# A fused transformer layer on eight cores: whole first loads, the last output columns in two groups, two store queues

## What was changed

The first loads become fewer: the own tile in one load instead of two, key blocks 0 and 1 in one load instead of two. ScalarE splits both halves of the own tile first. The filler products of ones go from 18 to 26 ahead of the first block, and from 7, 4 and 1 to one alone before block 2. In the own tile's blocks the products with the weights' high part come first for both banks, and TensorE waits for the weights' low part only ahead of the third kind. At the end the last 512 output columns of the last hidden block go into two other banks of 256 columns, one group after the other; what the seven hidden blocks before put into their bank is added to `h` ahead. The columns are then handled in pieces of 512, 256 and 256, the sum of the squares of the first two pieces enters the root as its bias, and the store is cut at column 640, its second part issued by ScalarE on its own queue.

```diff
-KEY_LOADS = ((0, 1), (1, 2), (2, 4), (4, 6), (6, 8))
+KEY_LOADS = ((0, 2), (2, 4), (4, 6), (6, 8))
-ONES_BEFORE = {1: 7, 2: 4, 3: 1}
+ONES_BEFORE = {2: 1}
+PIECES = slice(0, 512), slice(512, 768), slice(768, D)
+DVE_COLS = 640
+        LAST_BANK = (0, 1)
# sync: loads and the store
+            sp.dma_start(own_x[:, :], xt_in[0, :, :]).then_inc(own_loaded, 16)
             for i, (lo, hi) in enumerate(KEY_LOADS):
-                if i < 2:
-                    sp.dma_start(own_x[:, HALVES[i]], xt_in[0, :, HALVES[i]]).then_inc(own_loaded[i], 16)
                 sp.dma_start(w_raw[:, lo * KEY_COLS:hi * KEY_COLS], wk_in[:, lo * KEY_COLS:hi * KEY_COLS]).then_inc(wk_loaded[i], 16)
...
-            for c in range(2):
-                sp.wait_ge(out_ready[c], 1)
-                sp.dma_start(out[:, c * 512:(c + 1) * 512], h[:, c * 512:(c + 1) * 512]).then_inc(out_stored, 16)
+            sp.wait_ge(out_ready[0], 1)
+            sp.dma_start(out[:, 0:DVE_COLS], h[:, 0:DVE_COLS]).then_inc(out_stored, 16)
# scalar: start
+            for i in range(2):
+                own_hi_of(i)
             for i, (lo, hi) in enumerate(KEY_LOADS):
-                if i < 2:
-                    own_hi_of(i)
                 act.wait_ge(gains_loaded, 16)
# scalar: end
-            for c in range(2):
-                act.wait_ge(h_ready, 4 + c + 1)
-                last = A.activation(yc[:, c * 512:(c + 1) * 512], h[:, c * 512:(c + 1) * 512], ACT.Square,
-                                    accum_out=stat[:, 12 + c:13 + c])
-            last.then_inc(final_sq, 1)
+            for i, c in enumerate(PIECES):
+                act.wait_ge(h_ready, 5 + i + 1)
+                last = A.activation(yc[:, c], h[:, c], ACT.Square, accum_out=stat[:, 12 + i:13 + i])
+                if i == 1:
+                    last.then_inc(final_sq, 1)
+            chain.done(last)
             act.wait_ge(final_sum, 1)
-            rsqrt(stat[:, 14:15], stat[:, 14:15], D).then_inc(final_rstd, 1)
+            chain.done(A.activation(stat[:, 14:15], stat[:, 14:15], ACT.Ln, scale=1.0 / D, bias=stat[:, 15:16]))
+            A.activation(stat[:, 14:15], stat[:, 14:15], ACT.Exp, scale=-0.5).then_inc(final_rstd, 1)
...
-            copy(h[:, 512:D], yc[:, D + 512:2 * D], stat[:, 14:15]).then_inc(out_ready[1], 1)
+            copy(h[:, DVE_COLS:D], yc[:, D + DVE_COLS:2 * D], stat[:, 14:15]).then_inc(out_ready[1], 1)
+            act.wait_ge(out_ready[1], 1)
+            act.dma_start(out[:, DVE_COLS:D], h[:, DVE_COLS:D]).then_inc(out_stored, 16)
# vector: end
-            for c in range(2):
-                s = slice(c * 512, (c + 1) * 512)
-                dve.wait_ge(down_done, 2 * (NBLK - 1) + c + 1)
-                V.tensor_tensor(h[:, s], h[:, s], ps[:, DOWN_BANK[c], :], ALU.add).then_inc(h_ready, 1)
...
-            dve.wait_ge(final_sq, 1)
-            V.tensor_tensor(stat[:, 14:15], stat[:, 12:13], stat[:, 13:14], ALU.add).then_inc(final_sum, 1)
+            dve.wait_ge(down_done, 2 * (NBLK - 1))
+            V.tensor_tensor(h[:, 512:D], h[:, 512:D], ps[:, DOWN_BANK[1], :], ALU.add).then_inc(h_ready, 1)
+            dve.wait_ge(h_ready, 5)
+            for i, c in enumerate(PIECES):
+                if i == 2:
+                    dve.wait_ge(final_sq, 1)
+                    chain.done(V.tensor_tensor(stat[:, 15:16], stat[:, 12:13], stat[:, 13:14], ALU.add))
+                    V.tensor_scalar(stat[:, 15:16], stat[:, 15:16], 1.0 / D, EPS, ALU.mult, ALU.add).then_inc(final_sum, 1)
+                dve.wait_ge(down_done, 2 * (NBLK - 1) + i + 1)
+                V.tensor_tensor(h[:, c], h[:, c], ps[:, (DOWN_BANK[0], *LAST_BANK)[i], 0:c.stop - c.start], ALU.add).then_inc(h_ready, 1)
+                with_gain(i)          # yc = h * gfin for this piece
...
-            V.tensor_scalar(h[:, 0:512], yc[:, D:D + 512], stat[:, 14:15], None, ALU.mult).then_inc(out_ready[0], 1)
+            V.tensor_scalar(h[:, 0:DVE_COLS], yc[:, D:D + DVE_COLS], stat[:, 14:15], None, ALU.mult).then_inc(out_ready[0], 1)
# tensor: keys(n, kts), start, end
+                    places = ((n % 3, slice(0, KEY_A)), (3 + n % 3, slice(KEY_A, KEY_COLS)))
                     if n == 0:
                         products_of_ones(ONES_BEFORE.get(kt, 0))
                         pe.wait_ge(wk_hi_ready, kt + 1)
+                        for x, begins in ((hi, kt == 0), (lo, False)):
+                            for bank, c in places:
+                                T.matmul(ps[:, bank, 0:c.stop - c.start], x[:, t], w_h[:, c], start=begins, stop=False)
                         pe.wait_ge(wk_lo_ready, kt + 1)
+                        for bank, c in places:
+                            last = T.matmul(ps[:, bank, 0:c.stop - c.start], hi[:, t], w_l[:, c], start=False, stop=kt == KT - 1)
+                        continue
...
             pe.wait_ge(fills, 1)
-            products_of_ones(18)
+            products_of_ones(26)
...
+            def last_columns(u, hi, lo):
+                for half in range(2):
+                    for kt in range(HALF_KT):
+                        t, c = slice(kt * P, (kt + 1) * P), slice(kt * HB + half * HB // 2, kt * HB + (half + 1) * HB // 2)
+                        last = three(ps[:, LAST_BANK[half], 0:HB // 2], hi[:, t], lo[:, t], hi_of(u)[:, c], lo_of(u)[:, c],
+                                     kt == 0, kt == HALF_KT - 1)
+                    last.then_inc(down_done, 1)
             def down(b):
...
+                    if b == NBLK - 1 and c == 1:
+                        last_columns(u, a1_hi[:, s], a1_lo[:, s])
+                        continue
-                    part(ps[:, DOWN_BANK[c], :], u, a1_hi[:, s], a1_lo[:, s], range(HALF_KT), b == 0, b == NBLK - 1).then_inc(down_done, 1)
+                    part(ps[:, DOWN_BANK[c], :], u, a1_hi[:, s], a1_lo[:, s], range(HALF_KT), b == 0, b == NBLK - 1 - c).then_inc(down_done, 1)
```

More of the change, by code:

```diff
@@ L291, in build @@
         w_loaded = [sem(f"w_loaded{s}") for s in range(RAW_SLOTS + sum(more for _, more in RAW_JOIN))]
-        own_loaded = [sem(f"own_loaded{i}") for i in range(2)]
+        own_loaded = sem("own_loaded")
         xt_loaded = [sem(f"xt_loaded{s}") for s in range(XT_SLOTS)]
@@ L662, in own_hi_of @@
             def own_hi_of(i):
-                act.wait_ge(own_loaded[i], 16)
+                act.wait_ge(own_loaded, 16)
                 copy(a0_hi[:, HALVES[i]], own_x[:, HALVES[i]]).then_inc(xt_hi_ready if i else own_half_hi, 1)
@@ L1010, in _ @@
                     hidden_of(b + 1)
-            for c in range(2):
-                act.wait_ge(h_ready, 4 + c + 1)
-                last = A.activation(yc[:, c * 512:(c + 1) * 512], h[:, c * 512:(c + 1) * 512], ACT.Square,
-                                    accum_out=stat[:, 12 + c:13 + c])
-            last.then_inc(final_sq, 1)
+            for i, c in enumerate(PIECES):
[4 more added lines that the diff above has]
+            chain.done(last)
             act.wait_ge(final_sum, 1)
-            rsqrt(stat[:, 14:15], stat[:, 14:15], D).then_inc(final_rstd, 1)
+            chain.done(A.activation(stat[:, 14:15], stat[:, 14:15], ACT.Ln, scale=1.0 / D, bias=stat[:, 15:16]))
+            A.activation(stat[:, 14:15], stat[:, 14:15], ACT.Exp, scale=-0.5).then_inc(final_rstd, 1)
             act.wait_ge(final_rstd, 1)
-            act.wait_ge(gained, 2)
-            copy(h[:, 512:D], yc[:, D + 512:2 * D], stat[:, 14:15]).then_inc(out_ready[1], 1)
+            act.wait_ge(gained, 3)
+            copy(h[:, DVE_COLS:D], yc[:, D + DVE_COLS:2 * D], stat[:, 14:15]).then_inc(out_ready[1], 1)
+            act.wait_ge(out_ready[1], 1)
+            act.dma_start(out[:, DVE_COLS:D], h[:, DVE_COLS:D]).then_inc(out_stored, 16)
         @block.vector
@@ L1474, in _, with with_gain @@
             dve.wait_ge(gfin_loaded, 16)
-            for c in range(2):
-                s = slice(c * 512, (c + 1) * 512)
-                dve.wait_ge(down_done, 2 * (NBLK - 1) + c + 1)
-                V.tensor_tensor(h[:, s], h[:, s], ps[:, DOWN_BANK[c], :], ALU.add).then_inc(h_ready, 1)
-                dve.wait_ge(h_ready, 4 + c + 1)
-                V.tensor_tensor(yc[:, D + c * 512:D + (c + 1) * 512], h[:, s], gfin[:, s], ALU.mult).then_inc(gained, 1)
-            dve.wait_ge(final_sq, 1)
-            V.tensor_tensor(stat[:, 14:15], stat[:, 12:13], stat[:, 13:14], ALU.add).then_inc(final_sum, 1)
+            def with_gain(i):
+                c = PIECES[i]
+                dve.wait_ge(h_ready, 5 + i + 1)
+                V.tensor_tensor(yc[:, D + c.start:D + c.stop], h[:, c], gfin[:, c], ALU.mult).then_inc(gained, 1)
+            dve.wait_ge(down_done, 2 * (NBLK - 1))
[9 more added lines that the diff above has]
+                with_gain(i)
             dve.wait_ge(final_rstd, 1)
-            dve.wait_ge(gained, 1)
-            V.tensor_scalar(h[:, 0:512], yc[:, D:D + 512], stat[:, 14:15], None, ALU.mult).then_inc(out_ready[0], 1)
+            dve.wait_ge(gained, 3)
```

(12 more changed lines are left out.)

## What the kernel has to compute

```python
def rmsnorm(x, g):
    y = x * lax.rsqrt(jnp.mean(x * x, axis=-1, keepdims=True) + EPS)
    return y * g

# token mixer: one projection, its key columns are 256 (gla) + 16 (gate rank) + 256 (retention)
proj = rmsnorm(x, norm_mix_g) @ w_in          # (1024, 1024) @ (1024, ...)
...
h = h + jnp.square(jax.nn.relu(rmsnorm(h, norm_ffn_g) @ ffn_w1)) @ ffn_w2   # 1024 -> 4096 -> 1024
return rmsnorm(h, final_norm_g)
```

## The kernel as it stood

| what | value |
|---|---|
| time, median of 3 runs | 346.86 us (345.59 to 347.76) |
| the profiled execution's own time | 348.59 us |
| its span on the slowest core (core 7) | 346.8 us |
| spans of cores 0 to 7 | 344.9, 342.4, 342.4, 344.8, 343.1, 342.6, 343.5, 346.8 us |
| mean granted TensorE clock, cores 0 to 7 | 0.994, 0.999, 0.996, 0.990, 0.995, 0.995, 0.999, 0.985 |
| TensorE busy on core 7 | 335.7 us (97% of the span) |
| VectorE, ScalarE busy on core 7 | 259.8 us (75%), 233.4 us (67%) |
| HBM read | 78.59 MB, 228 GB/s over the span |

### Its profile

The page is one execution under the profiler, slowest core; times in us unless marked ns, Lnnn a source line. Parts: engine busy times, 40 slices in busy tenths (PEclk is TensorE's granted clock), DMA queues, the critical chain, the costliest instruction groups (busy, mean ns, idle before and its releaser), DMA issues.

```text
span 346.8 us, 4909 instructions; the slowest of 8 cores (342.4 to 346.8 us)
## 1 busy us (share of the span) xinstructions
PE 335.7 (97%) x1892; PEld 288.4 (83%) x1892; DVE 259.8 (75%) x324; ACT 233.4 (67%) x332; POOL 9.7 (3%) x11
## 2 busy tenths in 40 slices
PE   8599999999999999999999999999999999999993
PEld 8598989998788888889998888877788888888882
DVE  1524799789869973988989477687888997897743
ACT  3548797778277635665967295757689977797713
POOL 0000000000000005500000000000000000000000
PEclk9699999999999999999999999999999999999997
DMA  7997998335930003249699959938999999999401
GB/s 163 300 313 227 311 289 270 126 121 161 317 130 0 3 0 121 89 163 328 249 314 312 346 201 309 347 136 285 314 315 353 335 346 343 330 346 335 154 1 60
DMA packets 13671, 79.43 MB, mean 229 GB/s; under 512 B 1648, under 2 KB 2000, under 8 KB 5584
## 3 DMA queue, kind: packets, MB, share of 16 engines
q1 hardware_dynamic: 13504, 79.10, 68.8%
q10 hardware_dynamic: 144, 0.02, 0.0%
HBM read 78.59 MB, written 0.52 MB: 228 GB/s over the span
## 4 chain that ended last, share of the span: by engine, by line
PE 94%; DMA 3%; ACT 1%; DVE 0%; issue 0%; SPq 0%; DVEq 0%; ACTq 0%
PE ps L1497 28%; PE ps L1499 28%; PE ps L1498 28%; PE ps L1676 3%; DMA w_raw<-wk_in 3%; PE ps L1708 2%; PE ps L1569 1%; PE ps L1548 1%; PE ps L1517 1%; PE ps L1716 1%; PE ps L1738 1%; PE ps L1565 0%; PE ps L1729 0%; PE ps L1540 0%; SPq L569 0%
## 5 line engine op out<-in xcount | busy, mean ns | idle before, releaser
L638 ACT ACTIVATE w_parts<-w_raw 128x2048 fp32r<-128x2048 f32 x40 | 75.6, 1908 | 0.1
L1497 PE MATMUL ps<-w_parts,a_hi 128*128 128x512 f32 (+2 forms) x144 | 57.2, 397 | 3.7 <-DVE w_parts L1173 3.5
L1049 DVE TENSOR_TENSOR w_parts<-w_raw,w_parts 128x2048 fp32r<-128x2048 f32 x24 | 54.7, 2287 | 7.1 <-ACT w_parts L638 7.0
L1498 PE MATMUL ps<-w_parts,a_hi 128*128 128x512 f32 (+2 forms) x136 | 52.7, 387 | 0.0
L638 ACT ACTIVATE w_hi<-w_raw 128x2048 fp32r<-128x2048 f32 x22 | 41.6, 1910 | 2.5 <-DMA w_raw<-w_in 2.5
L1498 PE MATMUL ps<-w_raw_lo,a_hi 128*128 128x512 f32 x96 | 37.6, 392 | 0.0
L1499 PE MATMUL ps<-w_parts,own_x_lo 128*128 128x512 f32 (+1 forms) x96 | 36.9, 384 | 0.0
L1497 PEld LDWEIGHTS ps<-w_parts,a_hi 128*128 128x128 f32 x144 | 27.9, 194 | 9.7 <-ACT w_parts L638 3.7
L1497 PE MATMUL ps<-w_hi,a_hi 128*128 128x512 f32 x88 | 35.3, 401 | 0.2
L1049 DVE TENSOR_TENSOR w_raw_lo<-w_raw,w_parts 128x2048 fp32r<-128x2048 f32 x15 | 33.8, 2285 | 1.5 <-ACT w_parts L638 1.5
L1497 PE MATMUL ps<-w_parts,xt_hi 128*128 128x272 f32 x112 | 33.7, 301 | 0.0
(11 more groups left out here) (235 smaller groups left out, 718.8 us busy)
## 6 DMA issues: line engine op xcount, KB each, us to landing
w_raw<-w_in SPq DMA_DIRECT2D x62, 1024.0 KB, 11.7
xt_raw<-xt_in SPq DMA_DIRECT2D x7, 512.0 KB, 6.9
xr_raw<-xr_in SPq DMA_DIRECT2D x7, 512.0 KB, 8.5
w_raw<-wk_in SPq DMA_DIRECT2D x3, 528.0 KB, 10.2
mem_raw<-mem_in SPq DMA_DIRECT2D x1, 1024.0 KB, 4.8
w_raw<-wk_in SPq DMA_DIRECT2D x2, 264.0 KB, 6.5
own_x<-xt_in SPq DMA_DIRECT2D x2, 256.0 KB, 4.9
h<-x_in SPq DMA_DIRECT2D x1, 512.0 KB, 11.1
```

The lines of the kernel that those rows point to most:

```text
L638: return A.activation(dst, src, ACT.Copy, scale=scale)
L1049: V.tensor_tensor(lo_of(u), raw_of(u), hi_of(u).bitcast(F32), ALU.subtract).then_inc(w_lo_ready, 1)
L1497: T.matmul(dst, a_hi, b_hi, start=start, stop=False)
L1498: T.matmul(dst, a_hi, b_lo, start=False, stop=False)
```

## On the chip

New time over old: 0.9969, so close to no change.

The changed kernel takes 345.66 us (median), the kernel before 346.68 us in the same comparison: ratio 0.9969, 95% interval [0.9954, 0.9984]. That is 0.31% or 1.1 us faster, where 3.6 us was forecast and 343.3 us with a range of 341.2 to 346.0 us was written. (A few executions of either kernel in which one die was disturbed are left out of the ratios.) In every execution listed the time is the slowest core's span plus about 1.8 us.

A forecast was written before the change was run, and what follows sets the result against it. TensorE, busy for 97% of the span, was taken as the bound, with gaps only at the start and end. 346.9 us less 2.5 at the start and 1.1 at the end gave 343.3 us, range 341.2 to 346.0.

The forecast's parts named there:

- the end of the kernel gets shorter on every core: End chain from last add to stores: halved last columns, no VectorE detour for the sum, second queue; 1.1 us on every core.
- the 0.8 us put on these steps: Kernel's end: about 0.3 us off the add, 0.3 us off the square, 0.2 us from the sum's detour over VectorE.
- the second store queue: Kernel's end: two stores took 0.82 us to issue on one queue; using a second queue saves 0.3 us.
- the 256-column products cost nothing: Last products at the kernel's end: 256-column products add no time, as such ones pass at 0.12 us each.
- 2.5 us of the 4.4 us between the slowest and the fastest core can be won at the start: Start: spans 346.8 and 342.4 us differ by 4.4; slowest core gains 2.5, as one of eight may still fall.
- the fillers run to 9.8 us, leave 0.5 to 2 us, and so keep the clock on most cores: Start: 26 fillers at 0.34 us run to about 9.8 us; TensorE's gap shrinks from 3.50 to 0.5 to 2 us.
- the way to a longer time: Start: whole loads land later, wait 4 us, more cores lose the clock, 2 us more: 347.8 us; no separate chance given.
- key blocks 0 and 1 land about as late as block 1 did: First loads: the same bytes precede key block 1, so it arrives about as late as before, 11.29 us at core 7's ScalarE.
- nothing is won on the early cores: Start of core 1: no gain, as it waits for the load of tile 1 and of key blocks 4 to 7.
- the products with the high parts may go one VectorE pass earlier: Own tile's first products at the start: those with the high parts can begin one VectorE pass, 0.77 us, earlier.

## Looking back

### Why the prediction was too large

Main cause of the measured outcome: the new start helps the cores whose first loads land early, but on the cores whose loads land late TensorE still stands idle behind the fillers (the products of ones that keep it busy until the first key block is there), its clock falls to 1.2 GHz, and those cores set the time. With six more products of ones ahead of the first block, and nothing else changed, the clock stayed at 1.00 on all eight profiled cores and the ratio to the kernel before went from 0.9969 to 0.9942, 0.9 us. A forecast of 3.6 us less stands against 1.1 us. Of the 2.5 us between them some 0.5 us are missing at the end of the kernel, about 0.9 us at the start are the clock, and about 1.1 us are what subtraction leaves, an estimate; a spread of the cores that was taken 2 us too wide would explain them, and no run tests that by itself. The measured 345.66 us lies inside the stated range, near its upper end; the sum behind the forecast does not lead there.

- **That the end of the kernel gets shorter on every core** was right, its size was not: 1.1 us was forecast, 0.6 us came (5.95 to 5.35 us from the last add to the end, mean of eight cores; 5.42 us with the new end alone). From the rows of core 7 before and core 3 after: add to square start 0.72 to 0.45 us, square start to root start 0.95 to 0.54 us, so 0.68 us of the 0.8 us put on these steps. The term that failed is the second store queue, 0.3 us in the forecast: from the first store's issue to the end the traces show 3.20 us before and 3.21 us after (means of eight cores). With both stores put back on one queue the time from the last add to the end was 5.29 us. The 640-column scaling also costs 0.08 us ahead of the first issue (0.51 to 0.59 us). The Trainium skill's page "DMA: Bandwidth & Descriptors", section "Issuing engines are not separate DMA queues", says that transfers started from different engines run on the same 16 DMA engines and that starting them on several engines saves only the time to issue them. The trace agrees that no more than this is saved, and here even that time (0.33 us) came back as a longer landing (2.5 and 2.7 us instead of 2.2 and 2.3).
- **That the 256-column products cost nothing** was right to 0.06 us: from the first 512-column add to the last add it is 2.77 us on core 3 after (335.50 to 338.27 us) and 2.71 us on core 7 before (338.16 to 340.87 us). The adds of the last two groups are 1.42 us apart (336.85 and 338.27 us) for twelve products, 0.12 us each.
- **That 2.5 us of the 4.4 us between the slowest and the fastest core can be won at the start** failed at its base. The 4.4 us are those of one profiled execution, whose own time was 348.59 us, above the highest of the three timed runs (347.76). In 32 executions of the kernel before, beside the experiments, the medians are 344.35 us for the slowest and 341.95 us for the fastest core: 2.4 us. The forecast took from a median of 346.9 us a gap that the median does not have. Nor is the gap the clock's alone: with six more products of ones, and the clock at 1.00 on all profiled cores, the medians are still 2.0 us apart (342.5 and 340.5 us), and the slowest cores are those whose first blocks land late.
- **That the fillers run to 9.8 us, leave 0.5 to 2 us, and so keep the clock on most cores** failed on the cores that count. The pace of 0.34 us for each filler is the mean over the 18 of the kernel before (6.25 us on core 7), the slow first ones included, and the added ones ran faster (three and a half fillers in each us from 2 to 5 us, six from 6 to 8 us): on core 3 of the profiled execution the 26 took 8.04 us and ended at 9.03 us, the first two key blocks came to ScalarE at 10.56 us, the wait was 2.40 us, and the clock was 0.50 from 12 to 15 us. On cores 4 and 6 the fillers ended at 8.78 and 8.98 us, the waits were 2.24 and 2.10 us, and the clock fell likewise. The fall cost 0.86 us on core 3 (4.98 us from the first product to the start of the next tile, against 4.12 us on core 0, whose clock held behind a wait of 0.86 us). By the mean clock of the cores it became more frequent with the change: 2.0 cores per execution at 0.994 or less against 1.3 before. This is half of what the forecast named as the way to a longer time, that whole first loads make more cores lose the clock; the time did not grow, since those late cores still began the next tile earlier (15.96 to 16.42 us, against 17.07 to 19.07 us on the three fallen cores before). The Trainium skill's page "TensorE: Matmul & The Clock Gate", section "HAM oscillation — how this bites in real kernels", describes TensorE falling to its lower clock over a wait for loads, so that the next work starts slow. The trace agrees in the fall, not in its moment: the first products behind the wait still ran at 1.00, and 0.50 was granted from 0.4 to 0.8 us after they began (cores 4, 3 and 6).
- **That key blocks 0 and 1 land about as late as block 1 did** was right on the late cores (10.2 to 10.6 us after on cores 3, 4 and 6; 10.35, 10.47 and 11.29 us before on cores 0, 3 and 7) and too cautious on the early ones (8.1 to 8.7 us, against 9.1 to 9.6).
- **That nothing is won on the early cores** was wrong too, but the metric hides it: core 1 began tile 1, the tile behind its own, at 14.01 instead of 14.72 us, and with the new start alone the fastest core's median span fell by 1.1 us, the slowest core's by 0.4 us.
- **That the products with the high parts may go one VectorE pass earlier** was right in what it does. With the old order put back in the changed kernel the ratio was 1.0014, and in the profiled execution the clock fell on four cores; from the arrival of the first blocks at ScalarE to tile 1 it took 6.87 to 7.08 us there, against 5.81 to 5.96 us on the fallen cores with the new order, and about 5.5 against 5.00 to 5.41 us on early cores. Its worth lies mostly in the shorter wait.

What stays open: the ratios of the new end alone (0.9974), of the new start alone (0.9975) and of both (0.9969) have intervals of about 0.2% to either side, so the shares are read from the traces (0.6 us for the end, the rest for the start) and not from the times. The 0.9 us of the six more products of ones is a difference of two ratios whose intervals overlap a little, and a comparison on one chip gives the same size; that the clock held is plain from the count (1 of 10 executions with a core at 0.994 or less, against 18 of 19). Which length of wait brings the clock down is not shown. Whether whole or split first loads are better is not decided: split in the changed kernel they gave 0.9959 [0.9938, 0.9981], with the clock at 1.00 on all profiled cores, as block 0 then fills the wait.

### What to carry to other kernels

When the time is that of the slowest of several cores, take the spread of the cores from several executions, not from the profiled one alone, and ask which core a change helps: here early cores gained about 1 us that nobody sees. Filler work that is to keep TensorE's clock has to come close to the moment at which the latest core's data is ready, not the usual moment: with six more products of ones the longest wait in the profiled execution was 0.71 us, and the fastest core lost nothing by it (340.5 us with them, 340.7 without). How long added fillers run is read from the pace of the last ones, not from the mean of all. A store split over two queues is worth a look at the time from issue to landing before it is counted as a gain.

### What the runs showed of the hardware

- The same first loads land on different cores at quite different times in one execution: blocks 0 and 1 came to ScalarE between 8.12 us (core 7) and 10.56 us (core 3) in the trace after, and which cores are late changes from run to run (3, 4 and 6 there; 0, 2, 4 and 6 in the trace with the old order put back).
- The length of the wait alone does not tell whether the clock falls: with the new start alone core 7 waited 1.22 us behind the fillers, kept 1.00 up to 13 us and fell to 0.69 on average from 12 to 15 us, while core 5 waited 1.52 us with both stores on one queue and kept 1.00; core 0 of the changed kernel waited 0.86 us and kept 1.00.
- Two stores issued 0.06 us apart on two queues landed 2.5 and 2.7 us later; issued 0.39 us apart on one queue they landed 2.2 and 2.3 us later, and the span ended 3.21 and 3.15 us after the first issue (means of eight cores).
